# Scan preparation with channels on the partitions, normalised keys made in the columns section, B on C and U on V stacked

## The chip, the cores and the metric

One core of a Trainium2 chip runs the whole program. The time is the device time of one execution in microseconds. The engines are TensorE (PE, with its weight loads as PEld), VectorE (DVE), ScalarE (ACT), GpSimd (POOL) and SyncE (SP, which issues all DMAs here). Each engine runs its own instructions in order and waits on semaphores. TensorE runs at a granted clock of 1.2 or 2.4 GHz, which the profile gives as 0.50 or 1.00.

## The reference, cut to what matters

One encoder layer over two sequences of 512 and 1024 tokens, each with 16 meta tokens ahead, model width 1024. A projection gives RWKV-7 columns (r, k, v of 512 each and three small ones) and attention columns; the two groups are mixed by an output projection, and a SwiGLU FFN follows. The change concerns the RWKV part, a scan over 8 heads of 64 channels in two directions:

```python
decay = jnp.exp(-jnp.exp(-jax.nn.softplus(-w) - 0.5))      # w, a: small products of the lora columns
a = jax.nn.sigmoid(...)
kk = _heads(k * k_k); kk = kk / jnp.maximum(jnp.sqrt(jnp.sum(kk * kk, axis=-1, keepdims=True)), 1e-12)
k_dir = k[None] * (1.0 + (a - 1.0) * k_a)
def _wkv_step(S, xs):
    r_t, w_t, k_t, v_t, kk_t, a_t = xs
    sa = jnp.einsum('zbhvk,zbhk->zbhv', S, -kk_t)
    S = S * w_t[..., None, :] + sa[..., :, None] * (kk_t * a_t)[..., None, :] + v_t[..., :, None] * k_t[..., None, :]
    o = jnp.einsum('zbhvk,zbhk->zbhv', S, r_t)
    return S, o
bonus = jnp.sum(rh * _heads(k_dir[0] + k_dir[1]) * r_k, axis=-1, keepdims=True) * vh
```

## The kernel before, in words

The program runs in sections, one after the other: project (0 to 110 us), columns (111 to 407), qkv, attend (to 1057), scan (1057 to 2055), mixout, ffn.

**columns** (L284) makes the 1664 RWKV columns in 13 blocks of 128 channels, channels on the partitions, 1568 tokens along the row. Per block, SP loads the weights, ACT and POOL split them into a high and a low part (L380, L366), the PE runs three groups of 512 tokens (L474), ACT evicts them (L390), DVE applies the token shift in three instructions (L426 to L431), the PE turns the 12 blocks of r, k and v to tokens on the partitions (L488, L491), DVE evicts those (L439, L441), and SP stores them to the scratch tensor `rkv`.

**scan** (L1045) runs the recurrence in chunks of 64 tokens. A unit is 128 tokens (two chunks) of one direction. There are 25 units: one for the meta tokens and 24 that alternate between the directions, `s` 0 and 1. Each unit has three parts, and their steps have due times in units of one unit's period (PREP, LEVEL, BACK at L1001 to L1007): preparation from u - 1.4, level steps from u to u + 1.5, and the recurrence from u + 1.6 on. `scan_order` (L1035) sorts all steps of all units by due time, and every engine issues its share of that one list in that order.

- Preparation, tokens on the partitions: loads of r, k (L1227) and v (L1236, L1238); logits of w and a (L1508); kk, its square, sum, power and product (L1274 to L1280, L1339, L1403); cumulated logs by a product with a triangle (L1512) and the chunk sums (L1515); exponentials (L1352 to L1354); the weighted K, R, B, C ("weigh" on POOL L1286, L1288, "tilde" on DVE L1421 to L1424); 16 transposes of them (L1523) with evictions; the Gram products (L1532) and their masks (L1435); "first" on POOL (L1298, L1301), which puts the first level's inverse into XT; "dv" (L1544), the part of the right-hand side that comes from v; the bonus (L1291, L1293, L1429).
- Levels: x0 (L1443, a DVE transpose), then five times y (PE L1556), mask (DVE L1449), t (PE L1565), add and transpose (DVE L1456, L1459), which double the size of the inverted triangular blocks.
- Recurrence, twice per unit: carry (PE L1600), u (DVE L1469), solve (PE L1571), U (ACT L1374), state (PE L1578 with B and U, L1583 with C and V), H (DVE L1475, POOL L1320), at the end emit (L1619) and out (ACT L1380).

All preparation products pass through three PSUM banks in turn.

Of the kernel before, what the change touches and what calls it, by code (L numbers as in the profile page):

```python
# [283 lines left out]
def columns(nc, d, hT):  # L284

    h_hi, h_lo = hT
    with ExitStack() as ctx:
# [3 lines left out]
        keep = sb("co_keep", [P, MB])  # L291
        w_in = sb("co_w", [P, 2, KT, P])
# [18 lines left out]
        tp_done = sem("co_tp_done")  # L311
# [5 lines left out]
        w_view = d["w_in"].rearrange("(k p) n -> p k n", p=P)  # L317

        with nc.Block() as block:
            @block.sync  # L320
            def _(sp):
                sp.dma_start(ident[:, :], d["ident"]).then_inc(const_loaded, 16)
                sp.dma_start(mu[:, :, :], d["mu"]).then_inc(const_loaded, 16)

                def load(m, q):

                    wait(sp, lo_done, m - 1)
                    sp.dma_start(w_in[:, q, :, :], w_view[:, :, bass.ds(m * P, P)]).then_inc(w_loaded[q], 16)
# [25 lines left out]
                sp.wait_ge(lora_stored, 64)  # L354
                for q in range(2):
                    sp.wait_ge(tm_stored[q], 32 * ((MB - 1) // 2))

            @block.gpsimd
            def _(pool):
                for q in range(2):  # L360
                    for a in (0, 529, 530, 1571):
                        nc.gpsimd.memset(raw[:, q, a:a + 1], 0.0).then_inc(consts_made, 1)

                def split(m, q, turn):
                    pool.wait_ge(hi_done, m + 1)
                    nc.gpsimd.tensor_tensor(w_lo[:, q, :, :], w_in[:, q, :, :], w_hi[:, q, :, :].bitcast(F32),  # L366
                                            ALU.subtract).then_inc(lo_done, 1)

                split(0, 0, 0)
                with pool.Fori(0, (MB - 1) // 2) as i:  # L370
                    split(2 * i + 1, 1, i)
                    split(2 * i + 2, 0, i + 1)

            @block.scalar
            def _(act):
                def split(m, q, turn):
                    act.wait_ge(w_loaded[q], 16 * (turn + 1))

                    wait(act, group_done, 3 * (m - 1))
                    nc.scalar.activation(w_hi[:, q, :, :], w_in[:, q, :, :], ACT.Copy).then_inc(hi_done, 1)  # L380

                def evict(m, q):

                    wait(act, sh_done, m - 1)
                    for g, to in ((0, 17), (1, 547), (2, 1059)):
                        act.wait_ge(group_done, 3 * m + g + 1)
                        if g == 2:
                            for at in (1, 531):
                                nc.scalar.activation(raw[:, q, at:at + N_META], mm[:, 3, 0:N_META], ACT.Copy).then_inc(raw_done, 1)
                        nc.scalar.activation(raw[:, q, to:to + 512], mm[:, g, :], ACT.Copy).then_inc(raw_done, 1)  # L390

                split(0, 0, 0)
                split(1, 1, 0)
                evict(0, 0)

                def pair(i):
                    split(2 * i + 2, 0, i + 1)
                    evict(2 * i + 1, 1)
                    split(2 * i + 3, 1, i + 1)
                    evict(2 * i + 2, 0)  # L400

                pair(0)
                with act.Fori(1, (MB - 3) // 2) as i:
                    pair(i)
                split(MB - 1, 0, MB // 2)
                evict(MB - 2, 1)
                evict(MB - 1, 0)
                act.wait_ge(sh_done, MB)
                nc.scalar.activation(lora[0:32, 1:1571], sh[0:32, 1:1571], ACT.Tanh).then_inc(lora_done, 1)
                nc.scalar.activation(lora[64:128, 1:1571], sh[64:128, 1:1571], ACT.Tanh, scale=0.5).then_inc(lora_done, 1)  # L410

            @block.vector
            def _(dve):
                dve.wait_ge(const_loaded, 32)
                dve.wait_ge(consts_made, 8)
# [7 lines left out]
                def shift(m, q):  # L423
                    dve.wait_ge(raw_done, 5 * (m + 1))
                    n = ST - 2
                    v = step.inc(nc.vector.tensor_scalar(sh[:, 1:1 + n], raw[:, q, 1:1 + n], keep[:, bass.ds(m, 1)], None, ALU.mult))  # L426
                    dve.wait_ge(vec, v)
                    v = step.inc(nc.vector.scalar_tensor_tensor(out=sh[:, 1:1 + n], in0=raw[:, q, 0:n], scalar=mu[:, 0, bass.ds(m, 1)],
                                                                in1=sh[:, 1:1 + n], op0=ALU.mult, op1=ALU.add))
                    dve.wait_ge(vec, v)  # L430
                    nc.vector.scalar_tensor_tensor(out=sh[:, 1:1 + n], in0=raw[:, q, 2:2 + n], scalar=mu[:, 1, bass.ds(m, 1)],  # L431
                                                   in1=sh[:, 1:1 + n], op0=ALU.mult, op1=ALU.add).then_inc(sh_done, 1)

                def turned(m, q, turn):
# [8 lines left out]
                shift(0, 0)
                first = step.now()

                def pair(i):
                    step.enter(first + i * 4)
                    turned(2 * i, 0, i)
                    shift(2 * i + 1, 1)
                    turned(2 * i + 1, 1, i)  # L450
                    shift(2 * i + 2, 0)
                    assert step.k == 4

                pair(0)
                with dve.Fori(1, (MB - 1) // 2) as i:
                    pair(i)
                step.enter(first + 4 * ((MB - 1) // 2))
                dve.wait_ge(lora_done, 2)
                nc.vector.tensor_copy(lora[32:64, 1:1571], sh[32:64, 1:1571])
# [3 lines left out]
            def _(pe):  # L463
                pe.wait_ge(const_loaded, 32)

                def product(m, q):
                    pe.wait_ge(lo_done, m + 1)
                    pe.wait_ge(hi_done, m + 1)
                    for g in range(3):

                        wait(pe, raw_done, 5 * (m - 1) + (1, 2, 5)[g])
                        parts = [(w, x, k) for k in range(KT) for w, x in ((w_hi, h_hi), (w_lo, h_hi), (w_hi, h_lo))]
                        for j, (w, x, k) in enumerate(parts):
                            last = nc.tensor.matmul(mm[:, g, :], w[:, q, k, :], x[:, k, g * 512:(g + 1) * 512],  # L474
                                                    start=(j == 0), stop=(j == len(parts) - 1))
                            if g == 2:
                                last = nc.tensor.matmul(mm[:, 3, 0:N_META], w[:, q, k, :], x[:, k, META_COL:META_COL + N_META],
# [1895 lines left out]
```

## Time and profile before

| | |
|---|---|
| three runs | 3502.91, 3509.16 (median), 3512.40 us |
| profiled execution | 3521.26 us, its span 3519.5 us |
| busy in the span | PE 2968.1 us (84%), DVE 1513.7 (43%), POOL 1002.3 (28%), ACT 747.2 (21%) |
| mean granted clock | 0.856 |
| columns / scan | 111 to 407 us / 1057 to 2055 us |

Times in the profile are microseconds from the start of the span, unless marked ns. A row of a timeline merges equal neighbours (x32 is 32 instructions; an fp32 product is two of them); its busy time overlaps with its neighbours, since products are pipelined. What stands in brackets is the idle time of the engine before the row, and what ended it.

### The profile page before, as it was taken

What the parts mean: (1) busy time and instruction counts of PE and PEld (TensorE: products, weight loads), DVE (VectorE), ACT (ScalarE), POOL (GpSimd) and SP (SyncE); (2) the same over time, 40 slices, a digit from 0 to 9 for tenths busy, and PEclk for the clock granted to TensorE, in tenths of its full rate; (3) what the DMA queues carried; (4) which work ended last, traced back from release to release, by engine and by line L of the source; (5) the groups of instructions that cost most, each with busy time, mean ns of one, the idle gap of its engine ahead of it and who ended that gap; (6) DMA issues with size and microseconds to landing.
All of it is one profiled execution on the core that took longest, in us unless ns stands there. A gap on an engine that the chain in (4) does not pass through costs nothing. (4 is left out here: it accounts for less than half of the span.)

```text
span 3519.5 us, 63187 instructions
## 1 busy us (share of the span) xinstructions
PE 2968.1 (84%) x26231; PEld 2531.6 (72%) x26231; DVE 1513.7 (43%) x2442; ACT 747.2 (21%) x1266; POOL 1002.3 (28%) x637
## 2 busy tenths in 40 slices
PE   2799797999995887878878838969999967999996
PEld 1588684555554776767777826669999966999995
DVE  5234463344443455555554426632333253222324
ACT  2111111233332122222222111121212212211221
POOL 3111040000005335453443225532322322322322
PEclk9999895589985588887876759979999987999998
DMA  4122211000002011111110033342222105222210
GB/s 144 58 61 60 87 46 45 13 13 12 12 7 68 24 34 42 39 43 38 42 39 26 17 128 112 121 150 60 60 72 60 48 24 156 60 66 65 62 46 36
DMA packets 183963, 201.87 MB, mean 57 GB/s; under 512 B 13879, under 2 KB 141111, under 8 KB 183771
## 3 DMA queue, kind: packets, MB, share of 16 engines
q1 hardware_dynamic: 183770, 199.06, 18.3%
q8 instruction: 152, 2.49, 0.3%
q14 instruction: 41, 0.33, 0.0%
HBM read 155.06 MB, written 43.96 MB: 57 GB/s over the span
## 5 line engine op out<-in xcount | busy, mean ns | idle before, releaser
L2088 POOL TENSOR_TENSOR ff_w_lo<-ff_w,ff_w_hi 128x1024 fp32r<-128x1024 f32 x132 | 313.6, 2398 | 755.3 <-ACT ff_w_hi L2115 565.5
L2248 PE MATMUL ff_gu<-ff_x_hi,ff_w_hi 128*128 128x384 f32 x1408 | 472.2, 335 | 2.8 <-DVE ff_x_lo L2168 2.8
L2248 PE MATMUL ff_gu<-ff_x_hi,ff_w_lo 128*128 128x384 f32 x1408 | 471.7, 335 | 0.0
L2248 PE MATMUL ff_gu<-ff_x_lo,ff_w_hi 128*128 128x384 f32 x1408 | 471.6, 335 | 0.0
L1556 PE MATMUL sc_lb<-sc_X,sc_G 64*64 64x32 f32 x4000 | 182.8, 247 | 140.2 <-DVE sc_X L1443 138.8
L2179 DVE SCALAR_TENSOR_TENSOR ff_th<-ff_th,ff_gu 128x384 f32<-128x384 f32 x88 | 48.8, 554 | 581.1 <-ACT ff_th L2128 581.1
L1556 PEld LDWEIGHTS sc_lb<-sc_X,sc_G 64*64 64x64 f32 x4000 | 168.0, 167 | 149.4 <-DVE sc_X L1443 141.5
L2248 PEld LDWEIGHTS ff_gu<-ff_x_hi,ff_w_hi 128*128 128x128 f32 x1408 | 265.3, 188 | 4.4 <-DVE ff_x_lo L2168 3.6
L2248 PEld LDWEIGHTS ff_gu<-ff_x_hi,ff_w_lo 128*128 128x128 f32 x1408 | 265.3, 188 | 0.8
L2248 PEld LDWEIGHTS ff_gu<-ff_x_lo,ff_w_hi 128*128 128x128 f32 x1408 | 265.2, 188 | 0.0
L2193 DVE TENSOR_TENSOR ff_y<-ff_dn,ff_y 128x512 f32<-128x512 f32 x264 | 180.4, 690 | 136.5 <-PE ff_dn L2261 136.2
L935 PE MATMUL at_S<-at_kT,at_qT 64*128 64x512 f32 x320 | 210.5, 778 | 0.8 <-DVE at_qT L843 0.8
L2261 PE MATMUL ff_dn<-ff_w_hi,ff_a_lo 128*128 128x512 f32 x528 | 205.8, 390 | 0.0
L2261 PE MATMUL ff_dn<-ff_w_lo,ff_a_hi 128*128 128x512 f32 x528 | 205.8, 390 | 0.0
L2261 PE MATMUL ff_dn<-ff_w_hi,ff_a_hi 128*128 128x512 f32 x528 | 205.4, 389 | 0.0
L1565 PE MATMUL sc_lb<-sc_XT,sc_Y 64*64 64x32 f32 x4000 | 178.5, 251 | 1.9 <-DVE sc_Y L1449 1.9
L1565 PEld LDWEIGHTS sc_lb<-sc_XT,sc_Y 64*64 64x64 f32 x4000 | 167.8, 172 | 16.6 <-issue 7.9
L960 PEld LDWEIGHTS at_O<-at_kv,at_probsT 128*64 128x64 f32 x2560 | 101.0, 162 | 101.4 <-issue 66.4
L1320 POOL TENSOR_TENSOR sc_H<-sc_H,sc_WC 128x512 f32<-128x512 f32 x44 | 45.9, 1044 | 398.5 <-DVE sc_H L1475 398.5
L2128 ACT ACTIVATE ff_th<-ff_gu 128x384 f32<-128x384 f32 x88 | 43.3, 492 | 504.9 <-PE ff_gu L2248 504.9
L862 DVE TENSOR_REDUCE at_top<-at_S 128x1 f32<-128x1024 f32 (+1 forms) x96 | 100.3, 1045 | 115.8 <-PE at_S L935 114.2
L1256 POOL MEMSET sc_rk<- 128x1024 f32 x1 | 1.0, 952 | 516.8 <-POOLq L104 516.8
(251 smaller groups left out, 5800.6 us busy)
## 6 DMA issues: line engine op xcount, KB each, us to landing
ff_w<-in_w_ffn_in SPq DMA_DIRECT2D x88, 512.0 KB, 5.0
ff_w<-in_w_ffn_out SPq DMA_DIRECT2D x44, 512.0 KB, 3.7
sc_rk<-scratch_rkv SPq DMA_DIRECT2D x24, 512.0 KB, 3.4
scratch_rkv<-co_tm SPq DMA_DIRECT2D x12, 768.0 KB, 3.9
pj_x<-in_x SPq DMA_DIRECT2D x13, 512.0 KB, 3.6
co_w<-in_w_in SPq DMA_DIRECT2D x13, 512.0 KB, 4.6
scratch_scan<-sc_out SPq DMA_DIRECT2D x24, 260.0 KB, 2.1
mo_sc<-scratch_scan SPq DMA_DIRECT2D x24, 260.0 KB, 2.9
```

What stands on the lines that cost most here:

```text
L862: v = step.inc(nc.vector.tensor_reduce(top[:, h % 2:h % 2 + 1], S[:, h % 2].rearrange("p b c -> p (b c)")[:, 0:n * P], AX.X, ALU.max))
L935: last = nc.tensor.matmul(S[:, h % 2, b, :], qT[rows(h), q, h % 4, :], kT[rows(h), c:c + 512], start=True, stop=True)
L960: last = nc.tensor.matmul(O[c * 64:c * 64 + 64, h * HEAD:(h + 1) * HEAD], probsT[:, h % 2, at:at + P // 2], kv[:, first + k, P + g * HEAD: ...
L1320: nc.gpsimd.tensor_tensor(H[:, s], H[:, s], w, ALU.mult).then_inc(h_ok[s], 1)
L1556: last = nc.tensor.matmul(narrow(lb[half(c), s, narrow_of(h)], l), G[half(c), un.ring, c, h, half(c)], blocks(X[half(c), s, half(h)], l, s ...
L1565: last = nc.tensor.matmul(narrow(lb[half(c), s, slice(256 + 32 * h, 288 + 32 * h)], l), Y[half(c), s, l - 1, half(h)], blocks(XT[half(c), ...
L2088: nc.gpsimd.tensor_tensor(w_lo[:, q, x, :], w[:, q, x, :], w_hi[:, q, x, :].bitcast(F32), ALU.subtract).then_inc(done, 1)
L2128: nc.scalar.activation(th[:, :], gu[:, g, 0, 0:GRP], ACT.Tanh, scale=0.5).then_inc(th_done, 1)
L2179: v = step.inc(nc.vector.scalar_tensor_tensor(out=th[:, :], in0=th[:, :], scalar=1.0, in1=gu[:, g, 0, 0:GRP], op0=ALU.add, op1=ALU.mult))
L2193: nc.vector.tensor_tensor(y[:, t, c], dn[:, n % 4, :], y[:, t, c], ALU.add).then_inc(y_added, 1)
L2248: last = nc.tensor.matmul(gu[:, g, m, 0:GRP], ww[:, q, m, k * P:(k + 1) * P], xx[:, k, g * GRP:(g + 1) * GRP], start=(j == 0), stop=(j == ...
L2261: last = nc.tensor.matmul(dn[:, n % 4, :], aa[:, q, t * P:(t + 1) * P], ww[:, q, 2, c], start=(j == 0), stop=(j == len(parts) - 1))
```

## The change

- **columns** writes r, k and the normalised keys kk with channels on the partitions to a new scratch tensor `chT`, straight from the shifted columns. Only k and v are turned. The turned k is multiplied by k_k (DVE), squared (ACT), summed (DVE), raised to -1/2 and multiplied (POOL), turned back (PE), evicted (ACT) and stored. v goes to `rkv` as before. The loops are written out.
- **scan preparation** takes channels on the partitions. The logit product of a and the cumulated logs come out with channels on the partitions; the factors of DECAY that depend on the position in the chunk go from the exponentials' biases into the Gram masks and into three scales (`rate`). The four weighted products are written straight into KRT and BCT (DVE, tB, tK, tC, tR), so that only B and C are transposed, both of a chunk at once (turn0, turn1). The bonus becomes a product with r_k on the PE. kk, its normalisation, POOL's weigh and first, and the chunk sums go.
- **B on C, U on V.** B and C of a chunk lie on the two halves of the partitions in one tile `BC`, U and V in `UV`, so that the state is one product over 128 partitions. dv is no step of its own; its products accumulate into the carry's bank (`driven`), and the subtraction u on DVE becomes a scaled eviction on ACT (U1).
- **first** is an identity copied by ACT and a predicated copy on DVE, and x0's due time moves from u to u - 0.255.

```diff
-PREP_SLOTS = ("w", "a", "cum", "sum", "K", "R", "B", "C", "g00", "g01", "g10", "g11", "dv")
+PREP_SLOTS = ("w", "a", "c0", "c1", "bn", "T0", "T1", "g00", "g01", "g10", "g11")
...
+PREP = (("logitw", 0.0), ("tanhw", 0.02), ("logita", 0.04), ("eye", 0.05), ("tanha", 0.07), ("cum", 0.1), ("gate", 0.12), ("lift", 0.14),
+        ("kd", 0.17), ("decay0", 0.2), ("decay1", 0.25), ("rkd", 0.27), ("tB", 0.31), ("tK", 0.36), ("tC", 0.41), ("tR", 0.46),
+        ("bonus", 0.48), ("outbn", 0.5), ("turn0", 0.51), ("outT0", 0.54), ("turn1", 0.56), ("outT1", 0.59),
+        ("gram0", 0.62), ("mask00", 0.66), ("mask01", 0.7), ("gram1", 0.73), ("mask10", 0.77), ("mask11", 0.81), ("first0", 0.85), ("first1", 0.89))
+LEVEL = (("x0", -0.17),) + ...
+BACK = (("carry0", 0.03), ("U1_0", 0.1), ("solve0", 0.16), ("U0", 0.21), ("state0", 0.28), ("H0", 0.34),
+        ("carry1", 0.48), ("U1_1", 0.55), ("solve1", 0.61), ("U1", 0.66), ("state1", 0.73), ("H1", 0.79), ("emit", 0.87), ("out", 0.95))
...
 # columns, PE
+                for i in range(MB):
+                    pe.wait_ge(lo_done, i + 1)
+                    pe.wait_ge(hi_done, i + 1)
+                    group(i, 0)
+                    group(i, 1)
+                    if i - 1 in K_BLOCKS or i - 1 in V_BLOCKS:
+                        turn(i - 1)
+                    group(i, 2)
+                    if i - 2 in K_BLOCKS:
+                        back(i - 2)
...
 # columns, DVE: keys
+                        nc.vector.tensor_tensor(tm[:, m % 2, 4 * b:4 * b + tiles, :], tp[:, b, 0:tiles * P].rearrange("p (t f) -> p t f", f=P),
+                                                by.broadcast_to([P, tiles, P]), ALU.mult).then_inc(kq_done, 1)
...
 # scan, SP: load
+                        sp.wait_ge(rkd_ok, un.u - 1)
+                        sp.wait_ge(tR_ok, un.u - 1)
+                    for x in range(3):
+                        sp.dma_start(x_in[:, un.par, x, :].rearrange("p (j t) -> p j t", j=4),
+                                     d["chT"][x, :, col:col + P].rearrange("(j p) t -> p j t", p=P)).then_inc(in_loaded[un.par], 16)
...
 # scan, POOL
+                        nc.gpsimd.tensor_tensor(kd[:, :], gate[:, :], x_in[:, un.par, 1, :], ALU.mult).then_inc(kd_ok, 1)
+                        nc.gpsimd.tensor_tensor(rkd[:, :], kd[:, :], x_in[:, un.par, 0, :], ALU.mult).then_inc(rkd_ok, 1)
...
 # scan, ACT
+                        for j in range(4):
+                            cols = slice(j * P, (j + 1) * P)
+                            last = nc.scalar.activation(gate[:, cols], ta[:, cols], ACT.Identity, bias=k_b[:, j:j + 1], scale=k_a[:, j:j + 1])
...
+                        nc.scalar.activation(part(Wi), both[:, :, 0, :], ACT.Exp, scale=HALF_DECAY)
+                        nc.scalar.activation(part(We), both[:, :, 1, :], ACT.Exp, scale=-HALF_DECAY)
+                        nc.scalar.activation(part(Wd), both[:, :, 0, :], ACT.Exp, scale=-HALF_DECAY).then_inc(w_ok, 1)
...
 # scan, DVE
+                    if name == "tB":
+                        dve.wait_ge(w_ok, 2 * u + 2)
+                        dve.wait_ge(lift_ok, u + 1)
...
+                        nc.vector.tensor_tensor(outer(BCT[:, x]), chunks(lift[:, :]), chunks(Wi[:, :]), ALU.mult).then_inc(tB_ok, 1)
...
+                        nc.vector.copy_predicated(heads(XT[half(c), un.ring, :])[:, :, odd],
+                                                  level_mask[half(c), 1 - s, 0:1, odd].bitcast(U32).broadcast_to([CHUNK, RH, CHUNK // 2]),
+                                                  G[half(c), un.ring, c, :, half(c)][:, :, odd]).then_inc(first_ok, 1)
...
 # scan, PE
+                        for j in range(4):
+                            cols = slice(j * P, (j + 1) * P)
+                            last = nc.tensor.matmul(b[:, cols], up[64:97, s, cols], lo[64:97, x, :], start=True, stop=True)
...
+                            for j in range(2):
+                                last = nc.tensor.matmul(b[:, j * 256:(j + 1) * 256], tw[:, (2 * n + j) * P:(2 * n + j + 1) * P], tri[:, s, :], start=True, stop=True)
...
+                            last = nc.tensor.matmul(b[:, 0:RH], rkd[:, j * P:(j + 1) * P], r_k[:, j, :], start=(j == 0), stop=(j == 3))
...
+                            last = nc.tensor.transpose(b[:, j * P:(j + 1) * P], BCT[:, x, j, c * P:(c + 1) * P], ident[:, :])
...
-                            nc.tensor.matmul(st[half(e), half(j)], Bt[half(c), un.ring, ch], UV[half(c), un.ring, c, ch],
-                                             start=(j == 0), stop=False, skip_group_check=True)
...
+                            last = nc.tensor.matmul(st[half(e), half(j)], BC[:, un.ring, c, ch], UV[:, un.ring, c, ch], start=True, stop=True)
...
-                        last.then_inc(carried, 1)
+                        driven(un, c, False).then_inc(carried, 1)
```

## Rows read from the trace of the kernel before

**Rows 1.** Busy time (instructions) of PE, PEld, DVE, ACT, POOL; granted clock; DMA.
```profile
200.00:300.00 100.00, 100.00 (x529) 84.78 (x528) 41.12 (x35) 14.48 (x30) 12.00 (x5) 1.00 0.23 67
1385.00:1420.00 35.00, 28.36 (x579) 25.67 (x577) 20.80 (x35) 8.76 (x16) 16.70 (x12) 0.85 0.13 41
```

**Rows 2.** All instructions of line L1443, x0: ns, first and last start.
```profile
L1443 DVE STREAM_TRANSPOSE sc_X<-sc_XT x25: 698/698/702, 1104.5 to 1985.7; 128x512 f32<-128x512 f32 x25
```

**Rows 3.** Waits of the scan: total us, times, longest.
```profile
PE sc_lb L1556 <- DVE sc_X L1443: 138.8, 24, 6.2
```

**Rows 4.** Timeline of the PE over one unit: start, busy us, line, tiles, shape.
```profile
1407.08 1.92 PE L1556 MATMUL sc_lb<-sc_X,sc_G 64*64 64x32 f32 x32 [6.13 <-DVE sc_X L1443]
...
1414.63 0.66 PE L1523 MATMUL sc_pb<-sc_ident,sc_Bt 128*128 128x128 f32 x4
...
1423.82 1.15 PE L1619 MATMUL sc_co<-sc_UV,sc_G 128*64 128x64 f32 x32
...
1426.71 1.13 PE L1508 MATMUL sc_pb<-sc_up,sc_lo 33*128 33x512 f32 x4
1428.07 1.13 PE L1600 MATMUL sc_co<-sc_H,sc_KRT 128*128 128x128 f32 x8 [0.23 <-ACT sc_out L1380]
...
1430.09 1.12 PE L1571 MATMUL sc_co<-sc_U,sc_XT 64*64 64x64 f32 x16
1431.45 1.12 PE L1512 MATMUL sc_pb<-sc_tw,sc_tri 128*128 128x512 f32 x2 [0.25 <-ACT sc_tw L1332]
1432.42 0.95 PE L1515 MATMUL sc_pb<-sc_halves,sc_tw 128*128 128x2 f32 x8
1433.30 0.68 PE L1578 MATMUL sc_st<-sc_UV,sc_Bt 64*64 64x64 f32 x16
...
1434.60 1.12 PE L1556 MATMUL sc_lb<-sc_X,sc_G 64*64 64x32 f32 x32 [0.15 <-DVE sc_X L1459]
1441.85 1.92 PE L1556 MATMUL sc_lb<-sc_X,sc_G 64*64 64x32 f32 x32 [6.13 <-DVE sc_X L1443]
```

**Rows 5.** Timeline of POOL and DVE ahead of x0 in the same unit.
```profile
1393.12 1.27 POOL L1301 TENSOR_TENSOR sc_XT<-sc_XT,sc_eye 128x512 f32<-128x512 f32 x1
...
1402.38 0.69 DVE L1421 TENSOR_TENSOR sc_We<-sc_kk,sc_We 128x512 f32<-128x512 f32 x1 [0.80 <-ACT sc_We L1354]
...
1402.99 1.75 DVE L1422 TENSOR_TENSOR sc_Wd<-sc_rk,sc_Wd 128x512 f32<-128x512 f32 x1
...
1406.33 0.70 DVE L1443 STREAM_TRANSPOSE sc_X<-sc_XT 128x512 f32<-128x512 f32 x1
```

**Rows 6.** Busy times and granted clock of two short stretches (scan, attend).
```profile
1411.00:1413.00 2.00, 2.00 (x12) 2.00 (x11) 0.90 (x2) 0.95 (x2) 0.00 (x0) 0.55 0.02 3
806.00:808.00 2.00, 2.00 (x3) 0.67 (x2) 0.00 (x0) 1.22 (x3) 0.00 (x0) 0.50 0.00 0
```

**Rows 7.** Timeline of DVE, x0 at both ends of a long interval.
```profile
1580.75 0.70 DVE L1443 STREAM_TRANSPOSE sc_X<-sc_XT 128x512 f32<-128x512 f32 x1
...
1624.86 0.70 DVE L1443 STREAM_TRANSPOSE sc_X<-sc_XT 128x512 f32<-128x512 f32 x1
```

**Rows 8.** Groups of instructions of the scan: busy us, mean ns, idle before.
```profile
L1459 DVE STREAM_TRANSPOSE sc_X<-sc_XT 128x512 f32<-128x512 f32 x100 | 71.2, 712 | 3.4
L1435 DVE TENSOR_TENSOR sc_G<-sc_pb,sc_gram_mask 128x512 f32<-128x512 f32 x100 | 64.4, 686 | 65.5 <-PE sc_pb L1532 65.5
...
L1320 POOL TENSOR_TENSOR sc_H<-sc_H,sc_WC 128x512 f32<-128x512 f32 x44 | 45.9, 1044 | 398.5 <-DVE sc_H L1475 398.5
...
L1475 DVE TENSOR_TENSOR sc_H<-sc_st,sc_H 64x256 f32<-64x256 f32 x88 | 36.7, 417 | 15.6 <-PE sc_st L1583 14.8
...
L1352 ACT ACTIVATE sc_Wi<-sc_pb,sc_count 128x512 f32<-128x512 f32 x25 | 17.2, 687 | 66.6 <-DVE sc_cx L1417 66.6
```

**Rows 9.** Timeline of the PE in attend, a wait.
```profile
804.33 1.16 PE L945 MATMUL at_PT<-at_ident,at_probs 128*128 128x128 f32 x8 [1.72 <-ACT at_probs L814]
```

**Rows 10.** DMA issues: count, KB each, median us to landing.
```profile
scratch_rkv<-co_tm SPq DMA_DIRECT2D x12, 768.0 KB, 3.9
```

More of the change, by code:

```diff
@@ L392, in _ @@
[L392 to L407, printed above, removed]
+                    nc.scalar.activation(w_hi[:, m % 2, :, :], w_in[:, m % 2, :, :], ACT.Copy).then_inc(hi_done, 1)
@@ L443, in _ @@
[L443 to L457, printed above, removed]
+                    nc.vector.scalar_tensor_tensor(out=sh[:, q, 1:1 + n], in0=raw[:, q, 2:2 + n], scalar=mu[:, 1, m:m + 1],
+                                                   in1=sh[:, q, 1:1 + n], op0=ALU.mult, op1=ALU.add).then_inc(sh_done, 1)
@@ L463, in _ @@
             def _(pe):
[L464 to L474, printed above, removed]
+                pe.wait_ge(const_loaded, 48)
@@ new lines, in group @@
+                def group(m, g):
+                    wait(pe, raw_done, 5 * (m - 1) + (1, 2, 5)[g])
+                    parts = [(w, x, k) for k in range(KT) for w, x in ((w_hi, h_hi), (w_lo, h_hi), (w_hi, h_lo))]
+                    for j, (w, x, k) in enumerate(parts):
+                        last = nc.tensor.matmul(mm[:, g, :], w[:, m % 2, k, :], x[:, k, g * 512:(g + 1) * 512],
+                                                start=(j == 0), stop=(j == len(parts) - 1))
+                        if g == 2:
+                            last = nc.tensor.matmul(mm[:, 3, 0:N_META], w[:, m % 2, k, :], x[:, k, META_COL:META_COL + N_META],
@@ L507, in qkv @@
+                for i in range(MB):
+                    pe.wait_ge(lo_done, i + 1)
[5 more added lines that the diff above has]
+                    group(i, 2)
+                    if i - 2 in K_BLOCKS:
+                        back(i - 2)
 def qkv(nc, d, hT):
@@ L996 @@
 STEPS = NT
-PREP_SLOTS = ("w", "a", "cum", "sum", "K", "R", "B", "C", "g00", "g01", "g10", "g11", "dv")
+PREP_SLOTS = ("w", "a", "c0", "c1", "bn", "T0", "T1", "g00", "g01", "g10", "g11")
 HALF_DECAY = DECAY / 2
-PREP = (("kkr", 0.0), ("logits", 0.02), ("square", 0.04), ("tanh", 0.06), ("ssq", 0.1), ("unit", 0.12), ("kd", 0.18), ("cum", 0.2),
-        ("shift", 0.27), ("decay", 0.3), ("weigh", 0.36), ("tilde", 0.4), ("turnK", 0.47), ("outK", 0.5), ("pair", 0.52),
-        ("turnB", 0.56), ("outB", 0.59), ("bonus", 0.62), ("gram0", 0.66), ("mask0", 0.7), ("gram1", 0.74), ("mask1", 0.79),
-        ("first", 0.84), ("dv", 0.88), ("outdv", 0.93))
-LEVEL = (("x0", 0.0),) + tuple((f"{x}{l}", (l - 1 + at) / 5) for l in range(1, LEVELS) for x, at in (("y", 0.05), ("mask", 0.25), ("t", 0.5), ("add", 0.75)))
-BACK = (("carry0", 0.03), ("u0", 0.08), ("solve0", 0.15), ("U0", 0.2), ("state0", 0.27), ("H0", 0.34),
-        ("carry1", 0.48), ("u1", 0.53), ("solve1", 0.6), ("U1", 0.65), ("state1", 0.72), ("H1", 0.79), ("emit", 0.87), ("out", 0.95))
+PREP = (("logitw", 0.0), ("tanhw", 0.02), ("logita", 0.04), ("eye", 0.05), ("tanha", 0.07), ("cum", 0.1), ("gate", 0.12), ("lift", 0.14),
[3 rows of a table added]
+LEVEL = (("x0", -0.17),) + tuple((f"{x}{l}", (l - 1 + at) / 5) for l in range(1, LEVELS) for x, at in (("y", 0.05), ("mask", 0.25), ("t", 0.5), ("add", 0.75)))
+BACK = (("carry0", 0.03), ("U1_0", 0.1), ("solve0", 0.16), ("U0", 0.21), ("state0", 0.28), ("H0", 0.34),
+        ("carry1", 0.48), ("U1_1", 0.55), ("solve1", 0.61), ("U1", 0.66), ("state1", 0.73), ("H1", 0.79), ("emit", 0.87), ("out", 0.95))
+RING = 4
+LEAD, LEVEL_SPAN, BACK_AT = 1.4, 1.5, 1.6
+UNITS = 2 * STEPS + 1
 class Unit:
```

771 lines of the change are left out of this document (421 added, 350 removed).

## The prediction

> **What bounds the kernel now.** Of the sections only two are edited: columns (111 to 407 us) and scan (1057 to 2055 us). I read first the busy times by stretch [rows 1]: in columns the PE is busy 100.00 of 100 us at a granted clock of 1.00, so there only PE work counts; in the scan it is busy 28.36 of 35 us at 0.85, and no other engine is above 21 us. So the scan is PE work in program order plus whatever stops it. Next the first level transpose x0, of which each of the 25 units has one [rows 2]: from the first to the last, 24 intervals take 1985.7 - 1104.5 = 881.2 us, a mean of 36.7.
>
> The list of waits [rows 3] shows one stop: 138.8 us in 24 waits of the PE's level product y1 for x0. The PE timeline of one unit [rows 4] shows its place: 6.13 us at 1407.08 and again at 1441.85, a period of 34.8 us. The other engines' timeline [rows 5] shows why. POOL had the matrix ready at 1393.12 + 1.27 = 1394.4, but DVE issues in order, and x0 stands behind the next unit's tilde step (We, Wd, Bt), which waits for the exponentials; Wd alone takes 1.75 us because POOL runs beside it. x0 starts at 1406.33, 12 us after its input.
>
> The wait costs a second time: y1 after it lasts 1.92 us, against 1.12 for the y at 1434.60 [rows 4], and the granted clock is still 0.55 between 1411 and 1413 [rows 6]. That is 5 us at 1.2 instead of 2.4 GHz, some 2.4 us lost. In five of the 24 intervals the low level lasts for most of a unit: x0 at 1580.75 and at 1624.86, 44.1 us apart [rows 7].
>
> **PE work per unit after the change, in warm time.** Of [rows 4], from the start of one row to the start of the next, or its duration where a wait follows:
> - unchanged: ten level products of about 1.02, four half-unit solves and carries, two grams, one emit.
> - transposes: 16 become 8; four take 0.66 at most (0.52 overlapped): minus 1.05.
> - state: two runs of 16 instructions each for B and C (0.68 and about the same) become one run of 16: minus 1.1.
> - the halves sum (0.88) goes. The one 512-column cum product (0.97 for two instructions) becomes four of 256 columns, twice the columns: plus 0.97.
> - logits: 1.13 for both becomes 0.57 for w and, for a, eight instructions like the carry's, 1.06: plus 0.5.
> - bonus: eight instructions of 8 columns, like the sum's eight: plus 0.88.
> - dv (32 instructions, as emit's 1.15, 1.0 overlapped) goes; its products come back in the carry, but there all eight of a chunk use one quadrant as in solve, 0.85 a chunk: plus 0.7.
>
> Sum: -1.05 - 1.1 - 0.88 + 0.97 + 0.5 + 0.88 + 0.7 = about 0. The work was 34.8 - 6.1 - 2.4 - 0.6 (small waits) = 25.7 and stays 25.7. So stacking pays for what channels on the partitions cost, and the gain can only come from the wait.
>
> **What is late next.** x0 now has due time u - 0.255, ahead of the next unit's tB, and its inputs come from DVE itself, so the 6.13 us goes. I sorted the due times of the diff and walked through one warm unit, t4(u-1) at 0, then bonus, carry1(u-2), turn0, t1, turn1, solve1, y5, gram0, y2, gram1 (ends 10.95), state1, t5, t2, emit, logitw (ends 15.35), y3. Two places stop the PE.
> - y3 needs add2 and its transpose on DVE, in order behind mask10, mask2, the H add, mask11, add5, first0, first1. From 11.1: 0.65 + 0.4 + 0.85 + 0.65 + 0.45 + 2F + 0.45 + 0.65 (masks, H halves and transposes by [rows 8]) = 15.2 + 2F. F is the predicated copy of 64 x 256 elements, shown nowhere. The H add of 64x256 has 0.42, Wd beside POOL 1.75: I take 0.42, the same shape and engine. y3 at 16.05: a wait of 0.7 (up to 3.3).
> - Then y3 17.1, carry0 19.05, logita 20.1, cum 22.05, t3 23.05, solve0 23.95. ACT, in order: tanha 20.85, U1_0 21.45, gate 22.45 (four quarter-width pieces; between 0.7 and 2.8 by the 0.69 of a full exponential [rows 8]; I take 1.0, the short end, as they are a quarter each), decay0 23.9 (three half-width exponentials of 0.4 and WC), U0 24.7, decay1 26.15. state0 waits 0.8 for U0; y4 ends 26.3, y1 27.3. But t4 needs mask4, which is queued on DVE behind tB(u+2), H0 and tK: tB waits for decay1, 26.25 to 26.95, H0 27.8, tK 28.5 or, beside POOL's H product of 1.04 [rows 8], up to 1.75 long and 29.5, mask4 0.4 more. So t4 starts at 28.9 to 29.9 rather than 27.3.
>
> Period: 29.4 warm, against 34.8 to 35. POOL drops from some 17 us a unit to 5 and bounds nothing.
>
> **The clock.** The waits left are 0.7, 0.8 and about 2 us. In attention a wait of 1.72 us [rows 9] is followed by 0.50 granted [rows 6], and the same place repeats every block. So I expect the 2 us wait to lower the clock once per unit, at the price seen now, 2.4: a period of 31.8. For the units in which it stays low longer I take four, as now, but with a dense run (carry, logita, cum) to bring it back: 29.4 + some 10 = 40.
>
> **Edges.** The first unit's chain loses kk, square, sum, power and a product: now 30 us (first input at 1074 to x0), then some 19 to 22 by the same walk at the low clock, with two more start loads: minus 8. The last units' chain gets the driven products, unhidden at the low clock: plus 3. Inputs come as 512-byte pieces now; the present store of 768 KB in such pieces lands in 3.9 us [rows 10] and the load is issued a unit and a half ahead, so it is hidden; uncovered it would cost those 4 us a unit. Columns: 12 blocks x 14 transposes become 8 x 14 + 4 x 14, the same 168; keys and units (DVE some 11 us, POOL some 10 of the 22.8 a block) lie beside 22 us of PE work: 0, bounds -3 to +6. Of its new waits, ACT's square (for DVE's keys) has the third eviction queued behind it, for which the next block's third group waits, a block later; DVE's shift now waits for a store or a turn two blocks back. SP's loads in the scan wait for rkd and tR of the unit two back, and stores and value loads are queued behind them; each has a unit of time.
>
> **Sum.** 20 x 31.8 + 4 x 40 = 796 against 881.2: -85; edges -5. The profiled execution took 3521.3 (span 3519.5 and 1.8 around it), so 3431; the median of the runs shown is 12.1 lower: **3419**.
>
> **Rivals.**
> - *The clock stays up through the short waits.* 21 x 29.4 + 3 x 40 = 737: -144 - 5, **3360**. For it: waits of 0.2 us in the unit now leave it high, and 16 transposes become 8. Against: [rows 9]. The Trainium skill (TensorE: Matmul & The Clock Gate, section Why this matters for your kernels) warns only of gaps longer than any forecast here, and by it this rival would be the forecast; the 1.72 us wait speaks against it.
> - *DVE and the ACT chain take over.* Strided products of DVE run at Wd's 1.75 and F too: y3 at 18.7, t4 at 33.65, plus 2.4: 36 a unit, 865 in all, -16 - 5: **3488**. For it: 1.75 is there now; against: POOL, which caused it, is nearly gone.
> - *The clock stays low (slower).* All PE work at half clock is about 46 a unit (1.8 x 25.7; now 44.1 with cover). From nine such units of 24 on, the gain is gone (9 x 46 + 15 x 31.8 = 891). With 14: 644 + 318 = 962, +81 - 5: **3585**. Place: t4, after the 2 us wait; what follows it is narrow (bonus, driven, transposes). For it: the units of 44 us; against: they are five.
> - *The columns section gives it back*: each block's turn would have to wait over 4 us; nothing in [rows 1] suggests it.
>
> **Chances.** Forecast 0.46, clock up 0.27, DVE/ACT 0.15, low clock 0.10, columns 0.02. Faster by over 0.3% (about what a measurement of this kernel tells from none): all of the first two, two thirds of the third: 0.83; within 0.07; slower 0.10. The forecast alone spans 3380 to 3455 (F and tK at their ends); the range takes in the two rivals on either side, 3340 to 3500, and leaves out the low clock and less than 3340.
>
> **What would show it.** No wait of y1 for x0; a wait of t4 for mask4 of about 2 us and of y3 for the transpose of about 1; x0 about 32 us apart; PE instructions per unit at 25.7 us warm; DVE products tB to tR near 0.7; one fall of the granted clock per unit, after t4's wait. Wrong if the clock stays at 1.00 or 0.50 over whole units, or if columns grow past 297 us.

## The result, and the profile after

The changed kernel took 3581.06 us (median of four runs, 3550.44 to 3593.75) against 3506.03 for the kernel before: a ratio of 1.020 with a 95% interval of 1.013 to 1.027. I had forecast 3419, in a range of 3340 to 3500. The profiled execution took 3593.75 us, 72.5 more than that of before, with a mean granted clock of 0.834 (before 0.856). Ratios leave out executions more than 1.5% above the fastest of their kernel, one of four for the even order below (3479.42 us, at a mean clock of 0.843), so that order does not hold the high level in every execution.

First the stretches, with the columns of [rows 1]. The first row of the 900 us is of the kernel before, the other rows are of the kernel after.

```profile
1100.00:2000.00 900.00, 744.11 (x13156) 672.44 (x13157) 490.08 (x806) 208.45 (x376) 392.29 (x283) 0.76 0.12 35
```
```profile
1100.00:2000.00 900.00, 862.58 (x11285) 762.76 (x11284) 355.83 (x641) 228.02 (x516) 105.63 (x83) 0.65 0.12 33
1319.00:1340.00 21.00, 20.19 (x385) 17.64 (x384) 10.33 (x20) 8.53 (x16) 1.41 (x2) 1.00 0.18 52
1343.00:1385.00 42.00, 42.00 (x445) 37.32 (x444) 14.82 (x27) 7.84 (x16) 2.59 (x2) 0.50 0.12 33
```

The PE is busier than before (862.58 of 900 us, against 744.11), and yet the granted clock fell from 0.76 to 0.65. In the last row it is busy for all of 42 us, at 0.50. So the time did not go into a new wait; it went into work done at half the clock. The first levels show it, all of them and then two neighbours at the high level of the clock:

```profile
L1521 DVE STREAM_TRANSPOSE sc_X<-sc_XT x25: 702/704/705, 1078.3 to 2044.2; 128x512 f32<-128x512 f32 x25
```
```profile
1308.13 0.70 DVE L1521 STREAM_TRANSPOSE sc_X<-sc_XT 128x512 f32<-128x512 f32 x1
...
1337.82 0.70 DVE L1521 STREAM_TRANSPOSE sc_X<-sc_XT 128x512 f32<-128x512 f32 x1
```

The 24 intervals take 966.0 us, a mean of 40.25 (before 881.2 and 36.7, [rows 2]). A unit at the high level throughout takes 29.7, but only two do; twenty of the others take 37 to 50. The waits of the PE in the 900 us (total, times, longest) are short ones:

```profile
PE sc_st L1660 <- ACT sc_UV L1451: 14.8, 20, 0.9
PE sc_lb L1639 <- DVE sc_Y L1527: 14.3, 16, 1.0
PE sc_lb L1630 <- DVE sc_X L1537: 7.2, 11, 1.3
```

The 138.8 us of [rows 3] are gone. What is left are state0 for U0, t4 for mask4, and y3 for its transpose. The PE timeline at the end of the quick unit shows what such a wait does:

```profile
1336.36 1.99 PE L1590 MATMUL sc_pb<-sc_tri,sc_tw 128*128 128x256 f32 x8
1338.28 1.12 PE L1639 MATMUL sc_lb<-sc_XT,sc_Y 64*64 64x32 f32 x32
1339.24 1.12 PE L1653 MATMUL sc_co<-sc_U,sc_XT 64*64 64x64 f32 x16
1341.28 0.69 PE L1660 MATMUL sc_st<-sc_UV,sc_BC 128*64 128x64 f32 x16 [0.92 <-ACT sc_UV L1451]
1341.90 3.44 PE L1630 MATMUL sc_lb<-sc_X,sc_G 64*64 64x32 f32 x64
1345.13 1.91 PE L1639 MATMUL sc_lb<-sc_XT,sc_Y 64*64 64x32 f32 x32
1346.97 1.87 PE L1596 MATMUL sc_pb<-sc_r_k,sc_rkd 128*128 128x8 f32 x8
...
1382.18 3.78 PE L1590 MATMUL sc_pb<-sc_tri,sc_tw 128*128 128x256 f32 x8
1385.89 1.40 PE L1639 MATMUL sc_lb<-sc_XT,sc_Y 64*64 64x32 f32 x32
```

After 0.92 us of waiting the two y take 3.44 us, where two take 2.06 at the high level. The low level then lasts for a whole unit, until cum has run (3.78 us here, 1.99 at the high level). Following the granted clock through the scan in short stretches, I counted 20 falls from 1148 us on. Each came within 3.5 us of the end of a wait of 0.68 to 1.28 us, all but the first at state0 or t4. Of the 20 rises ahead of them, 10 came in or right behind cum and 10 behind the run gram0, y2, gram1, state1. None came anywhere else. Such a wait does not decide it alone: in the two units that take 29.7 us the same waits came, 0.68 us at state0 and 0.89 at t4, and the clock stayed up.

Where the 72.5 us are, from the starts of the first and last x0 and of the sections' first products: columns +3.7 (first product of the next section at 416.55, before 412.83); the untouched qkv and attend -19.1, at a granted clock of 0.83 instead of 0.80 in this execution; first product of the scan to the first x0 -10.9 (19.2, before 30.1); the 24 intervals +84.8; from the last x0 to mixout +12.5. The remaining 1.5 us lie behind that.

### The profile page after: what moved, and what is told of

It reads as the page before. It is cut to its first block and busy times, and to the rows that moved or that the text cites. A ratio compares the mean times of both kernels' runs of the same rounds, so it can differ in the third digit from the quotient of the medians.

```text
span 3591.9 us, 61317 instructions
## 1 busy us (share of the span) xinstructions
PE 3150.5 (88%) x25595; PEld 2687.0 (75%) x25595; DVE 1426.9 (40%) x2337; ACT 805.8 (22%) x1489; POOL 757.8 (21%) x446
## 5 line engine op out<-in xcount | busy, mean ns | idle before, releaser
L1630 PEld LDWEIGHTS sc_lb<-sc_X,sc_G 64*64 64x64 f32 x4000 | 183.8, 182 | 44.0 <-DVE sc_X L1537 22.0
L1639 PEld LDWEIGHTS sc_lb<-sc_XT,sc_Y 64*64 64x64 f32 x4000 | 176.6, 181 | 41.1 <-DVE sc_Y L1527 20.1
L1630 PE MATMUL sc_lb<-sc_X,sc_G 64*64 64x32 f32 x4000 | 196.4, 260 | 10.5 <-DVE sc_X L1537 10.1
L1639 PE MATMUL sc_lb<-sc_XT,sc_Y 64*64 64x32 f32 x4000 | 188.7, 259 | 17.4 <-DVE sc_Y L1527 17.4
L1025 PE MATMUL at_S<-at_kT,at_qT 64*128 64x512 f32 x320 | 200.9, 747 | 0.8 <-DVE at_qT L933 0.8
L1375 POOL TENSOR_TENSOR sc_H<-sc_H,sc_WC 128x512 f32<-128x512 f32 x44 | 56.5, 1284 | 515.2 <-DVE sc_H L1547 515.2
L547 PE MATMUL co_mm<-h_hi,co_w_hi 128*128 128x512 f32 x312 | 134.1, 430 | 13.2 <-POOL co_w_lo L402 13.2
```

The costliest lines, as they stand in the source:

```text
L547: last = nc.tensor.matmul(mm[:, g, :], w[:, m % 2, k, :], x[:, k, g * 512:(g + 1) * 512], start=(j == 0), stop=(j == len(parts) - 1))
L1025: last = nc.tensor.matmul(S[:, h % 2, b, :], qT[rows(h), q, h % 4, :], kT[rows(h), c:c + 512], start=True, stop=True)
L1375: nc.gpsimd.tensor_tensor(H[:, s], H[:, s], w, ALU.mult).then_inc(h_ok[s], 1)
L1630: last = nc.tensor.matmul(narrow(lb[half(c), s, 32 * h:32 * h + 32], l), G[half(c), un.ring, c, h, half(c)], blocks(X[half(c), s, half(h)] ...
L1639: last = nc.tensor.matmul(narrow(lb[half(c), s, 256 + 32 * h:288 + 32 * h], l), Y[half(c), s, l - 1, half(h)], blocks(XT[half(c), un.ring, ...
```

## The experiments

The theories, as the expectations name them. **A**: the short waits of PE lower the clock. **B**: the mix of small products holds it low whatever the waits are. **C**: the long stop let the clock rise again. **D**: the wide work that stood behind the stop did, and the change took it away. **E** and **F** came out of the first runs: a stretch of narrow products lowers the clock even without a wait; or the mix is too thin on average. "Wide" are products over 128 rows and 128 columns of the array that write at least 128 columns an instruction (carry, cum, turn; gram, over 64 rows, nearly so). "Narrow" are the others (y, t, solve, driven, state, emit, the logits), and bonus too, which covers the array but writes only 8 columns an instruction.

**The waits taken away.**

```diff
-("cum", 0.1) ("tB", 0.31) ("tK", 0.36) ("tC", 0.41) ("first0", 0.85) ("first1", 0.89) ("U1_0", 0.1) ("U0", 0.21)
+("cum", 0.175) ("tB", 0.4) ("tK", 0.43) ("tC", 0.44) ("first0", 0.93) ("first1", 0.96) ("U1_0", 0.06) ("U0", 0.195)
```

> The changed kernel with eight due times moved, so that PE finds other work where it now waits: cum between solve0 and state0 (covers U0), U0 ahead of decay0, tB, tK and tC behind mask4 (for t4), first behind add2 (for y3). All instructions stay. Theory A, short waits: every fall of the clock in the changed kernel's scan follows a wait of 0.7 to 1.0 us at state0 or t4; without them the clock stays at 1.00 and a unit costs its warm work, 29.7 us less 2.4 us of waits, 27.3. 24 intervals of 27.5 are 660 us against 966: about 3275 us. Theory B, narrow products: the mix of products holds the clock at 0.50 whatever the waits are; only the waits go, at most 2.4 us a unit: 3525 to 3550 us, scan clock still near 0.65.

Measured: 3402.28 us, ratio to before 0.970 (0.962 to 0.977). Neither A's 3275 nor B's 3525 to 3550. The 24 intervals take 750.8 us. Rows of its first levels, its PE timeline, and its clock:

```profile
1257.62 0.70 DVE L1521 STREAM_TRANSPOSE sc_X<-sc_XT 128x512 f32<-128x512 f32 x1
1284.60 0.70 DVE L1521 STREAM_TRANSPOSE sc_X<-sc_XT 128x512 f32<-128x512 f32 x1
```
```profile
1403.50 2.30 PE L1639 MATMUL sc_lb<-sc_XT,sc_Y 64*64 64x32 f32 x64
1405.73 1.15 PE L1697 MATMUL sc_co<-sc_UV,sc_G 128*64 128x64 f32 x32
1406.81 1.12 PE L1578 MATMUL sc_pb<-sc_up,sc_lo 33*128 33x512 f32 x2
1407.87 1.12 PE L1630 MATMUL sc_lb<-sc_X,sc_G 64*64 64x32 f32 x32
1408.92 1.16 PE L1678 MATMUL sc_co<-sc_H,sc_KRT 128*128 128x128 f32 x8
1410.01 1.14 PE L1647 MATMUL sc_co<-sc_UV,sc_G 64*64 64x64 f32 x16
1411.08 1.16 PE L1583 MATMUL sc_pb<-sc_lo,sc_up 33*128 33x128 f32 x8
1412.16 1.12 PE L1639 MATMUL sc_lb<-sc_XT,sc_Y 64*64 64x32 f32 x32
1413.12 1.67 PE L1653 MATMUL sc_co<-sc_U,sc_XT 64*64 64x64 f32 x16
1414.73 1.65 PE L1590 MATMUL sc_pb<-sc_tri,sc_tw 128*128 128x256 f32 x3
```
```profile
1404.00:1412.00 8.00, 7.94 (x152) 6.74 (x148) 4.45 (x9) 3.17 (x5) 0.00 (x0) 1.00 0.22 68
1412.00:1414.00 2.00, 2.00 (x46) 1.88 (x45) 0.99 (x2) 1.64 (x4) 0.00 (x0) 0.86 0.00 0
1414.00:1420.00 6.00, 6.00 (x42) 4.58 (x42) 1.74 (x4) 3.37 (x11) 2.54 (x2) 0.50 0.01 3
```

A unit without waits takes 1284.60 - 1257.62 = 26.98 us: that is the PE's work after the change, in this order. The waits were worth 2.7 us of the 29.7. But the clock still falls, here at 1413.5, with no row of the PE showing a wait. In the steady units of this run that happens at two places only: behind t5, t2, emit, logitw, y3, with the one wide carry0 and then driven, logita and t3 still in between, as in the rows above; and behind y4, y1, t4, bonus. A unit with a fall at both takes up to 45 us. At other times the clock stays up through both places, for 106 us from 1232 on. So A is only a part of it.

**One wait alone.** tB, tK and tC moved as above, nothing else.

> The changed kernel with only tB, tK and tC moved behind mask4, so that t4's wait goes and those of state0 (0.7 to 0.9 us) and y3 (0.5 to 0.8) stay. Theory A with one wait enough for a fall: three of the 20 falls in steady units came right after state0's wait, so falls go on, less often: 3380 to 3530 us. Theory A with two waits within 5 us needed: the clock stays up, 28.9 us a unit, 24 x 28.9 = 694: 3310 us. Theory B: 3555 to 3580 us.

Measured: 3619.09 us, ratio 1.034 (1.030 to 1.039), outside all three expectations. The wait of t4 is gone, but the 24 intervals take 960.4 us, nearly the 966.0 of the change. The falls come where they came, behind state0's wait, y4, y1, t4, bonus, or behind y3's wait. Taking one of two causes away at that place gained nothing.

**The due time of x0 alone, in the kernel before and back in the kernel after.**

```diff
 # before
-LEVEL = (("x0", 0.0),) + ...
+LEVEL = (("x0", -0.17),) + ...
 # after
-LEVEL = (("x0", -0.17),) + ...
+LEVEL = (("x0", 0.0),) + ...
```

> The kernel before with x0's due time alone moved, as in the change (0.0 to -0.17): the 6.13 us stop goes and nothing else changes. Theory A: with no other wait of 0.7 us the clock stays up and a unit costs its 25.7 us of work and some small waits, 24 x 27 to 29 = 650 to 700 us against 881: 3275 to 3330 us. If another wait of about 1 us comes in its place, one fall a unit: 3400 to 3430 us. Theory C, the stop was what let the clock rise again soon after: without it the clock stays low for most of a unit as in the changed kernel, 24 x 40 = 960: about 3585 us.

> The changed kernel with x0's due time alone moved back (-0.17 to 0.0), so that y1 waits for x0 again, some 3.5 us a unit by the warm order of DVE. Theory C (a long stop brings the clock back soon): one fall and one rise a unit, 32.5 + 2.4 = 35 us, 24 x 35 = 840 against 966: about 3455 us, so a stop of PE makes it faster. Theory A, and theory D (what brings the clock back is the dense work that stood behind the stop, and the change took it away): the waits of state0 and t4 and the stop all lower the clock, nothing raises it sooner: 24 x 40 to 43, 3575 to 3650 us.

Measured: the kernel before with an early x0 took 3385.93 us, ratio 0.965 (0.962 to 0.968), between A's two ranges; its 24 intervals take 769.8 us. The changed kernel with a late x0 took 3690.92, ratio 1.052 (1.047 to 1.057), worse than either theory's range. C is false on both sides: in neither kernel does the stop help the clock. And this one due time alone gives more than the whole gain that I had forecast for the change; the rest of the change turned 3386 into 3581. A unit of the early x0 kernel at the high level:

```profile
1503.10 0.70 DVE L1443 STREAM_TRANSPOSE sc_X<-sc_XT 128x512 f32<-128x512 f32 x1
1531.37 0.70 DVE L1443 STREAM_TRANSPOSE sc_X<-sc_XT 128x512 f32<-128x512 f32 x1
```

28.27 us, of which the timeline shows 2.7 as waits (0.44, 0.30, 1.02, 0.47, 0.23 and 0.24): 25.57 us of PE work before the change, against 26.98 after it.

**Wide products spread.** All due times set anew, cum cut into its two halves; still no wait in a steady unit. The PE's order per unit in the even order:

```
y1 cum0 solve0 y4 state0 cum1 t1 bonus carry1 t4 turn0 y2 solve1 gram0 y5 t2 turn1 t5 y3 gram1 logitw state1 emit logita t3 carry0
```

> The changed kernel with its instructions unchanged and all due times set anew: still no wait of PE in a steady unit, and the products that fill the array over 128 rows or columns (carry, cum in two halves, gram, turn) placed one by one between the narrow ones (y, t, solve, driven, bonus, logits), so that no stretch holds only narrow ones. In the run without short waits, falls without any wait came at two places only: after t5, t2, emit, logitw, y3 and after y4, y1, t4, bonus. Theory E, a stretch of narrow products lowers the clock even when PE never waits: with none such the clock stays at 1.00, 24 x 27.1 = 650 us against 750.8: 3402 - 100 = about 3300 us. Theory F, the average mix is too thin in itself and the falls come at random places: no gain, or the clock never rises: 3400 to 3700 us.

> A second such order, with the wide products less evenly placed (state0, y1, cum1, y4, bonus, carry1 stand together, and logitw, logita, carry0, y3, solve0). Theory E: between the run without short waits and the even order, 3300 to 3400 us. Theory F: as for the even order, 3400 to 3700 us.

Measured: 3301.35 us for the even order, ratio 0.940 (0.936 to 0.944), and 3304.35 for the second, ratio 0.941 (0.938 to 0.944). Busy times and clock of the even order:

```profile
1100.00:1220.00 120.00, 118.95 (x1352) 105.09 (x1350) 47.95 (x85) 26.34 (x62) 9.43 (x7) 0.50 0.10 27
1224.00:1766.00 542.00, 540.08 (x10952) 482.98 (x10950) 322.94 (x611) 223.43 (x484) 93.59 (x82) 1.00 0.18 50
```
```profile
1487.05 0.71 DVE L1517 STREAM_TRANSPOSE sc_X<-sc_XT 128x512 f32<-128x512 f32 x1
1513.38 0.71 DVE L1517 STREAM_TRANSPOSE sc_X<-sc_XT 128x512 f32<-128x512 f32 x1
```

Once up, the clock of the traced execution stays at 1.00 for 542 us, 26.33 us a unit. F is false: the same instructions on average, in another order, keep the high level. The second order, less evenly spread, does as well, so how even it must be is not shown. Only the first units are still slow: the clock falls behind the waits of the start and does not rise again before 1224. This is the quickest version, level with the last run below, 200 us ahead of the kernel before and 280 ahead of the change.

**Work added at the two narrow places**, to the kernel without short waits; wide in one run, narrow in the other.

```diff
 # logitw: bank "w"; bonus: bank "bn"
+                        for j in range(4):
+                            nc.tensor.transpose(b[:, j * P:(j + 1) * P], ident[:, :], ident[:, :])
 # the control instead:
+                        for j in range(10):
+                            for c in range(2):
+                                nc.tensor.matmul(b[half(c), 32 * j:32 * j + 32], ident[half(c), half(c)], ident[half(c), 0:32], start=True, stop=True)
```

> The run without short waits, with work added: four transposes of the identity (128x128 each, result never read) ahead of bonus and four ahead of logitw, 0.62 us each time at the high clock, thus at the two places where the clock fell without a wait. Theory E: the clock stays up, 24 x 28.2 = 677 us against 750.8, so added work makes it faster: 3402 - 74 = about 3330 us. Theory F: 1.2 to 2.2 us a unit more, 3430 to 3455 us.

> The same at the same two places with narrow products, twenty of 64x64 by 32 columns each time, some 0.65 us. A control for the place and length alone. Theory E: no better than without filler, more falls: 3430 to 3520 us. If the filler only shifts where the falls come, it is as good as the dense one: about 3330 us.

Measured: 3314.49 us with wide work added, ratio 0.942 (0.937 to 0.947); 3468.61 with narrow work of the same length, ratio 0.986 (0.981 to 0.991). The same 610 us of the scan, first without added work, then wide, then narrow:

```profile
1165.00:1775.00 610.00, 609.94 (x10069) 539.64 (x10068) 305.55 (x566) 207.84 (x458) 86.96 (x76) 0.82 0.16 44
```
```profile
1165.00:1775.00 610.00, 609.37 (x11555) 541.21 (x11552) 349.90 (x648) 228.37 (x507) 96.17 (x84) 0.98 0.17 47
```
```profile
1165.00:1775.00 610.00, 609.89 (x10217) 543.46 (x10214) 272.60 (x503) 181.35 (x403) 76.54 (x67) 0.79 0.14 39
```

The PE is busy for 609 to 610 of 610 us in all three; the clock is 0.82, 0.98 and 0.79. Instructions whose result nobody reads made the kernel some 90 us faster as wide ones (ratio 0.942 after 0.970) and some 60 us slower as narrow ones. That is E. The two kinds of added work differ both in the share of the array that they cover and in the columns that an instruction writes, so which of these counts is not shown. The Trainium skill (TensorE: Matmul & The Clock Gate, section Why this matters for your kernels) asks for no long idle gaps between bursts of products. By that rule alone the kernel without short waits would have kept the high level; the 0.82 says that a PE that is never idle can still lose it.

**Wide work put back into the changed kernel**, its own order and short waits kept: eight transposes of the identity, ahead of bonus in one run and behind it in the other.

```diff
 # bonus, the first run
+                        for j in range(8):
+                            nc.tensor.transpose(b[:, j % 4 * P:(j % 4 + 1) * P], ident[:, :], ident[:, :])
                         for j in range(4):
                             last = nc.tensor.matmul(b[:, 0:RH], rkd[:, j * P:(j + 1) * P], r_k[:, j, :], start=(j == 0), stop=(j == 3))
```
```diff
 # bonus, the second run
                         for j in range(4):
                             last = nc.tensor.matmul(b[:, 0:RH], rkd[:, j * P:(j + 1) * P], r_k[:, j, :], start=(j == 0), stop=(j == 3))
+                        for j in range(8):
+                            last = nc.tensor.transpose(b[:, (1 + j % 3) * P:(2 + j % 3) * P], ident[:, :], ident[:, :])
```

> The changed kernel in its own order, short waits and all, with eight transposes of the identity (128x128, result never read) ahead of bonus: as many as the change took away, and near the place where the kernel before had those of K and R (ahead of carry1, just after t4). Theory D, the change took away the dense work that brought the clock back after a fall: with it the clock rises again within each unit, some 6 us after the fall, 29.7 + 1.2 + 2.4 = 33.3 a unit, 24 x 33.3 = 800 against 966: about 3415 us. Theory A alone, the waits of state0 and t4 keep it low: only the added work counts, 1.2 us at the high and 2.2 at the low clock, 3610 to 3635 us.

> The changed kernel in its own order, with the eight transposes of the identity behind bonus instead of ahead of it, so that they stand directly ahead of carry1's eight wide instructions, as those of K and R did in the kernel before: 2.2 + 2.1 us of wide work in one piece at the low clock, where bonus (1.9 us, narrow) lay between in the last run. Theory D in this form (the change broke up the one piece of wide work behind the stop): the clock rises there in most units, 33 to 36 us a unit, 3415 to 3480 us. If not, as in the last run, only the added work counts: 3610 to 3640 us.

Measured: ahead of bonus 3626.32 us, ratio to before 1.027 (1.016 to 1.038), no better than the change itself. Behind bonus, so that they join carry1's eight wide instructions: 3501.10 us, ratio 0.998 (0.994 to 1.002), 80 us faster than the change although work was added. The second run, after a fall at 1369:

```profile
1368.08 1.57 PE L1641 MATMUL sc_lb<-sc_XT,sc_Y 64*64 64x32 f32 x32 [0.88 <-DVE sc_Y L1527]
1369.58 1.87 PE L1596 MATMUL sc_pb<-sc_r_k,sc_rkd 128*128 128x8 f32 x8
1371.31 1.95 PE L1598 MATMUL sc_pb<-sc_ident 128*128 128x128 f32 x8
1373.05 1.92 PE L1680 MATMUL sc_co<-sc_H,sc_KRT 128*128 128x128 f32 x8
1374.89 1.34 PE L1649 MATMUL sc_co<-sc_UV,sc_G 64*64 64x64 f32 x16
1376.17 0.66 PE L1606 MATMUL sc_pb<-sc_ident,sc_BCT 128*128 128x128 f32 x4
```
```profile
1369.00:1375.00 6.00, 6.00 (x38) 5.71 (x36) 2.00 (x5) 0.18 (x1) 0.00 (x0) 0.50 0.53 137
1376.00:1390.00 14.00, 13.19 (x297) 11.41 (x296) 8.08 (x15) 5.13 (x8) 1.04 (x1) 1.00 0.06 17
```

Some 3.6 us of wide work in one piece, 1371.31 to 1374.89, and the clock is back at 1376. In the steady units 19 of 22 rises come there, and the unit is down to 34.8 us (836.0 for 24). The first run has the same instructions, with bonus in between. So D holds, in a sharper form: between these two runs it counts whether the wide work stands in one piece. Such a piece is what the kernel before had at this place, the transposes of K and R and then the carry:

```profile
1410.64 1.11 PE L1523 MATMUL sc_pb<-sc_ident,sc_We 128*128 128x128 f32 x4
1411.55 1.06 PE L1523 MATMUL sc_pb<-sc_ident,sc_Wd 128*128 128x128 f32 x4
1412.40 1.25 PE L1600 MATMUL sc_co<-sc_H,sc_KRT 128*128 128x128 f32 x8
```

**The start of the scan.** The even order, with four transposes of the identity ahead of bonus and logitw in units 1 to 6.

> The even order with four transposes of the identity ahead of bonus and of logitw in units 1 to 6 only. In the even order the clock stayed at 0.50 from 1087 to 1224 us, after the waits of the first units, and at 1.00 for all 540 us after that. Theory E: dense work in the first units brings the clock back within one of them: units 2 to 4 fall from 42, 34 and 44 us to some 28 to 32, less 6 units x 1.2 us: 3301 - 25 = about 3275 us. If the low clock of the first units has another cause (loads, the meta unit): 3305 to 3315 us.

Measured: 3293.97 us, ratio 0.939 (0.932 to 0.947), between the two expectations and not to be told from the even order's 3301.35. The third to fifth of its intervals are 34.6, 33.6 and 27.5 us, against 33.9, 44.1 and 28.4: one unit came back sooner and paid for the work added. Inconclusive.

## Why the prediction was wrong

- **The stop goes**: right. x0 kept y1 waiting once, for 0.4 us, in place of 138.8.
- **The PE's work stays about 25.7**: wrong by some 1.3 us a unit. It was 25.57 and became 26.98 (26.33 in the even order, so it depends on the order, too). Two terms that were too small make most of it: driven takes 1.07 us a chunk, 1.15 more in all than dv (I had 0.7), and logitw alone takes 1.05, so that the logits cost 1.0 more, not 0.5. Cum, bonus, transposes and state came as walked.
- **The unknown durations**: the predicated copy has a mean of 728 ns, not the 420 I took; the four pieces of gate 484 ns each, 1.6 us in a row, not 1.0. Of DVE's products tB, tK and tR took near 0.7 as hoped, tC 1.04:

```profile
L1512 DVE COPY_PREDICATED sc_XT<-sc_level_mask,sc_G 64x256 f32<-64x256 uint32 x42 | 30.6, 728 | 0.7
L1496 DVE TENSOR_TENSOR sc_BCT<-sc_kd,sc_Wi 128x512 f32<-128x512 f32 x22 | 22.9, 1039 | 0.0
L1491 DVE TENSOR_TENSOR sc_BCT<-sc_lift,sc_Wi 128x512 f32<-128x512 f32 x22 | 15.5, 706 | 27.6 <-ACT sc_Wd L1419 27.6
```
```profile
L1406 ACT ACTIVATE sc_gate<-sc_ta,sc_k_b,sc_k_a 128x128 f32<-128x128 f32 x88 | 36.2, 484 | 0.3
```

- **What is late next**: the three places were right (y3, state0, t4), and t4's cause too, mask4 behind tB, H0 and tK. The sizes at the high clock were 0.8, 0.7 to 0.9 and 0.9 where I had 0.7, 0.8 and 2. The period at the high level came to 29.7 against 29.4: more work and less wait, two errors that cancel.
- **The clock: the step that failed.** I said that one fall a unit would cost 2.4 us, "the price seen now". That a fall comes at state0 or t4 was right. The price was more than four times that: the 24 intervals have a mean of 40.25 us against 29.7 at the high level, 10.6 us a unit. It was not a property of the fall but of what stood behind it: in the kernel before, y1, t4, the eight transposes of K and R and the carry followed the stop, and 5.6 to 8.6 us after most of the stops the clock was up again. I booked the transposes that go as a gain of 1.05 us and kept the price that they had made. After the change the clock rises only behind gram0 to state1 or in or right behind cum, 17 to 44 us after it fell, once 82. I had named carry, logita and cum as what brings the clock back, but only for four units.
- **The rival "the clock stays low"** at 3585 us came within 4 us of the 3581.06, by the right mechanism: after t4 "what follows it is narrow (bonus, driven, transposes)". That it came so close is luck: it had 14 units of 46 us and ten of 31.8, where twenty took 37 to 50, and its edges of -5 were +5.3, which the untouched sections outweighed with -19.1. I gave it 0.10 because the kernel before had only five long units; but the other 19 were short, as the run with the transposes behind bonus says, by the wide piece behind the stop, of which the change leaves only the carry. That piece did not raise the clock every time, or there would have been no long units. It needed one question more: is what ended the low clock still there?
- **"The clock stays up through the short waits"** was false for this order. Without the waits the clock still fell; it stayed up only with the wide work spread, and nearly so with wide work added.
- **DVE and ACT as the bound** did not happen: DVE is busy for 355.83 of 900 us.
- **Edges**: the start gave 10.9 us (I had 8), the end cost 12.5 (I had 3; the last units run at the low clock, too), columns 3.7 (0, bounds -3 to +6).

What the runs do not settle: how a stretch of work is weighed by the chip, so that neither the 3.6 us in one piece nor the order that holds the clock can be worked out ahead; which feature of the wide products counts; and whether the kernel before, with an early x0 and its wide products spread, would be quicker still than the 3301 us. Its 25.57 us of work a unit against 26.33 in the even order speak for it, but it was not tried.

## What to carry to other kernels

When a change takes away wide products next to a place where the PE waits, ask what brings the clock back there before booking their time as a gain. Read a stretch of low clock from both ends: what the PE did before it fell, and what it did before it rose. Where a stage is made of many narrow products, spread the few wide ones between them, and give every short wait other work; here that was worth 280 us with the same instructions in another order.

## What was not expected of the hardware

- The clock fell to 1.2 GHz with no wait of the PE (rows of 1404 to 1414 above, in the kernel without short waits), and in the changed kernel it stayed there through 42 us with the PE busy for 42.00.
- Eight transposes whose result is not read made the kernel 80 us faster behind bonus, and not faster ahead of it.
- Waits as short as 0.68 us stood ahead of falls, where narrow products followed. The Trainium skill (TensorE: Matmul & The Clock Gate, section A second HAM failure mode: psum-queue depth-cycling) tells of short idle times between groups of products that make the clock swing. The 20 falls of the changed kernel, each behind a wait of 0.68 to 1.28 us, agree with it; the falls of the kernel without short waits go beyond it.
